# Differential attention: the 112 steps of seven projected chunks laid evenly over all 32 units

### Which function is being tuned?

```python
h = rmsnorm(x, norm_w) @ w_in                      # 1024 x 1024 times 1024 x IN_COLS
(qa, ka, va, ga, qb, kb, vb, gb, qc, ...) = jnp.split(h, offsets, axis=-1)

def probs(qb, kk):                                 # one block of 128 queries, one of two maps
    sc = jnp.einsum('bqhd,bkhd->bhqk', qb, kk).astype(jnp.float32) * scale + bias
    return jax.nn.softmax(jnp.where(valid, sc, NEG), axis=-1)

a = probs(q1b, k1) - lam * probs(q2b, k2)
return jnp.einsum('bhqk,bkhd->bqhd', a.astype(v.dtype), v)
```

### What was edited?

The 112 steps are laid over all 32 units: unit n does the steps from 112n/32 to 112(n+1)/32, rounded down, that is three and four steps in turn. A half of 8 steps now ends in an even or an odd unit, and a unit can hold the end of one half and the beginning of the next. In such a unit the ending part is projected ahead of the turn, as before, the beginning part after the values of the unit before, and the copy out of the ended half stands ahead of the high part on ScalarE. Splits and loads of the chunks follow the first unit at which the slot of the weights is free. The last half ends in unit 31 instead of unit 27.

```diff
--- before.py
+++ after.py
@@ -881,13 +881,30 @@
         fill = Filler(nc, sig, ring, w_feat, xh, xl, [fb], FIRST_OF["diff"], FIRST_OF["swa"], feat_dram, gate_dram)
         block = ctx.enter_context(nc.Block())
 
-        def half_at(n):
-
-            u = LEAD + n // 2
-            return (u, range(4 * (n % 2), 4 * (n % 2) + 4)) if u < fill.halves else None
-
-        def split_at(n):
-            return (n + 7) // 4 if n % 4 == 1 and n < UN - 4 else None
+        STEPS = KT * (fill.halves - LEAD)
+
+        def step_of(n):
+            return STEPS * n // UN
+
+        def steps_at(n):
+
+            parts = []
+            for t in range(step_of(n), step_of(n + 1)):
+                u = LEAD + t // KT
+                if not parts or parts[-1][0] != u:
+                    parts.append((u, []))
+                parts[-1][1].append(t % KT)
+            return parts
+
+        def ended_at(n):
+            return [u for u, ks in steps_at(n) if ks[-1] == KT - 1]
+
+        def crosses(n):
+            return len(steps_at(n)) > 1
+
+        SPLIT_AT = {}
+        for j in range(2, fill.halves // 2 + 1):
+            SPLIT_AT[next(n for n in range(1, UN) if step_of(n) >= 2 * KT * (j - 2))] = j
 
         def scale_of(u):
             c = FIRST_OF["diff"] + u // 2 - QC
@@ -905,10 +922,10 @@
                 if pos == 1 and 1 <= h < A_H - 1:
                     sp.wait_ge(scored, 2 * NT * h)
                     load_a_stacks(sp, a_dram, stacks, h + 1, a_stack_in[(h + 1) % 2])
-                if half_at(n) and n % 2 == 1:
-                    fill.store(sp, half_at(n)[0])
-                if split_at(n):
-                    fill.load(sp, split_at(n) + 1)
+                for u in ended_at(n):
+                    fill.store(sp, u)
+                if n in SPLIT_AT:
+                    fill.load(sp, SPLIT_AT[n] + 1)
 
         @block.scalar
         def _(act):
@@ -943,15 +960,19 @@
                 h, pos = n // NT, n % NT
                 if n + 1 < UN:
                     exponential(n + 1, 0)
+                if crosses(n):
+                    for u in ended_at(n):
+                        fill.copy_out(act, u, scale_of(u))
                 high_part(n)
-                if half_at(n) and n % 2 == 1:
-                    fill.copy_out(act, half_at(n)[0], scale_of(half_at(n)[0]))
+                if not crosses(n):
+                    for u in ended_at(n):
+                        fill.copy_out(act, u, scale_of(u))
                 if n + 1 < UN:
                     exponential(n + 1, 1)
                 if pos == 0 and h >= 1:
                     write_out(h - 1)
-                if split_at(n):
-                    fill.split_high(act, split_at(n))
+                if n in SPLIT_AT:
+                    fill.split_high(act, SPLIT_AT[n])
             write_out(A_H - 1)
 
         @block.vector
@@ -1005,8 +1026,8 @@
                     mix(n + 1)
                 if n + 2 < UN:
                     add_bias(n + 2, 1)
-                if n >= 1 and split_at(n - 1):
-                    fill.split_low_on_vector(dve, split_at(n - 1))
+                if n - 1 in SPLIT_AT:
+                    fill.split_low_on_vector(dve, SPLIT_AT[n - 1])
 
         @block.tensor
         def _(pe):
@@ -1049,11 +1070,13 @@
             for n in range(UN):
                 if n + 2 < UN:
                     scores(n + 2, 0)
-                if half_at(n):
-                    fill.project(pe, *half_at(n))
+                ending, *beginning = steps_at(n)
+                fill.project(pe, *ending)
                 turn(n)
                 if n >= 1:
                     values(n - 1)
+                for part in beginning:
+                    fill.project(pe, *part)
                 if n + 2 < UN:
                     scores(n + 2, 1)
             values(UN - 1)
```

### What does the profiler show before the change?

The page is one execution under the profiler, slowest core; times in us unless marked ns, Lnnn a source line. Parts: engine busy times, 40 slices in busy tenths (PEclk is TensorE's granted clock), DMA queues, the critical chain, the costliest instruction groups (busy, mean ns, idle before and its releaser), DMA issues. The chain is left out here.

```text
span 819.7 us, 15621 instructions
## 1 busy us (share of the span) xinstructions
PE 746.2 (91%) x5980; PEld 643.5 (79%) x5980; DVE 539.4 (66%) x1256; ACT 420.8 (51%) x981; POOL 193.5 (24%) x121
## 2 busy tenths in 40 slices
PE   4699998998999999688979999898999999799996
PEld 4599876786778777567868878787999999678885
DVE  4786222053788889747737897799999999823332
ACT  5745121122556565437733322597999999722121
POOL 3663100000000000011133421534258543222220
PEclk9899999899999999779987989899999999999999
DMA  8610547154234421171144321500001111124431
GB/s 314 206 58 1 203 134 188 69 180 117 58 108 105 128 66 53 40 189 62 54 123 127 104 78 40 128 18 2 2 3 53 54 53 54 50 92 144 155 102 52
DMA packets 34091, 77.14 MB, mean 94 GB/s; under 512 B 5472, under 2 KB 14048, under 8 KB 33376
## 3 DMA queue, kind: packets, MB, share of 16 engines
q1 hardware_dynamic: 34016, 76.13, 30.8%
HBM read 57.77 MB, written 18.35 MB: 93 GB/s over the span
## 5 line engine op out<-in xcount | busy, mean ns | idle before, releaser
L1683 ACT ACTIVATE n_probs<-n_probs,n_negated_max 128x640 f32<-128x640 f32 (+7 forms) x128 | 94.9, 741 | 19.9 <-DVE n_negated_max L1743 18.9
L1752 DVE SCALAR_TENSOR_TENSOR n_probsT_low<-n_turned,n_probsT_high 128x512 f16<-128x512 f32 (+3 forms) x192 | 94.4, 520 | 14.4 <-ACT n_probsT_high L1693 12.3
L164 POOL TENSOR_TENSOR w_and_keys_low<-w_raw,w_and_keys_high 128x1024 fp32r<-128x1024 f32 x7 | 16.8, 2395 | 307.1 <-ACT w_and_keys_high L149 306.9
L825 PE MATMUL n_turned<-identity,n_probs 128*128 128x128 f32 x528 | 81.1, 278 | 3.8 <-ACT n_probs L1683 3.0
L1693 ACT ACTIVATE n_probsT_high<-n_turned 128x512 f16<-128x512 f32 (+3 forms) x192 | 80.9, 457 | 2.9 <-PE n_turned L825 2.3
L1887 PE MATMUL n_scores<-w_and_keys_high,stacks 128*128 128x256 f32 (+2 forms) x192 | 74.9, 390 | 3.7 <-DVE n_negated_max L1743 1.8
L825 PEld LDWEIGHTS n_turned<-identity,n_probs 128*128 128x128 f32 x528 | 61.1, 142 | 12.5 <-ACT n_probs L1683 9.2
L1888 PE MATMUL n_scores<-w_and_keys_low,stacks 128*128 128x256 f32 (+2 forms) x192 | 62.0, 333 | 0.0
L2082 PE MATMUL o_acc<-stacks,o_yT_high 128*128 128x512 f32 x128 | 51.3, 401 | 3.4 <-POOL o_yT_low L2055 3.4
L929 ACT ACTIVATE a_probsT_high<-a_turned 128x512 f16<-128x512 f32 (+3 forms) x48 | 21.8, 489 | 61.0 <-PE a_turned L825 61.0
L180 PE MATMUL a_projected<-xT_high,w_and_keys_high 128*128 128x512 f32 x128 | 51.5, 403 | 0.7 <-ACT staged L189 0.7
(11 more groups left out here) (278 smaller groups left out, 2181.2 us busy)
## 6 DMA issues: line engine op xcount, KB each, us to landing
w_raw<-in_w_feat SPq DMA_DIRECT2D x23, 512.0 KB, 4.1
stacks<-a_parts SPq DMA_DIRECT2D x48, 128.0 KB, 4.2
features<-staged SPq DMA_DIRECT2D x22, 256.0 KB, 4.3
s_raw<-features SPq DMA_DIRECT2D x18, 256.0 KB, 4.2
branches_b_c<-in_x SPq DMA_DIRECT2D x8, 512.0 KB, 3.9
silu_gates<-staged SPq DMA_DIRECT2D x16, 256.0 KB, 2.1
gatesT<-silu_gates SPq DMA_DIRECT2D x8, 512.0 KB, 5.5
keys_and_w_out_raw<-in_w_out SPq DMA_DIRECT2D x4, 1024.0 KB, 5.1
```

The lines of the kernel that those rows point to most:

```text
L825: mm = nc.tensor.transpose(dst[:, j, :], src[:, c:c + P], ident[:, :])
L1683: nc.scalar.activation(pr[:, n % PS, 0:w], pr[:, n % PS, 0:w], ACT.Exp, scale=-1.0, bias=nmax[:, hb % 4, qt:qt + 1], accum_out=sums[:, hb ...
L1752: nc.vector.scalar_tensor_tensor(out=ptl[:, g % GS, 0:k, :], in0=tp[g % TS][:, 0:k, :], scalar=PSCALE, in1=pth[:, g % GS, 0:k, :], op0=ALU ...
```

### How fast was the old version?

| what | before |
|---|---|
| median of three runs | 816.32 us (812.95 to 817.93) |
| the profiled execution: its own time | 821.46 us |
| the profiled execution: span | 819.7 us |
| TensorE (PE) busy | 746.2 us, 91% |
| VectorE (DVE) busy | 539.4 us, 66% |
| ScalarE (ACT) busy | 420.8 us, 51% |
| first and last matmul of the phase's projection | 190.0 and 331.2 us |
| last turn of the phase (unit 31) starts | 348.2 us |
| mean granted TensorE clock | 0.957 |
| a store of a half, from issue to landing (median) | 4.3 us |

### What was predicted before the run?

TensorE and the softmax chain were taken to limit together, in the last four units the chain alone. The terms -3.5 - 1.8 + 0.7 + 2.8 = -1.8 us took 816.3 to 814.5 us, range 809.5 to 819.

### Did it help?

Change in run time: +1.1%.

The changed kernel takes 823.21 us (median of 12 runs, 820.22 to 828.08) against 814.63 us for the kernel before in the same comparison (12 runs, 809.47 to 818.73). The ratio is 1.0111 with a 95% interval of 1.0078 to 1.0143, so the change costs 6.4 to 11.6 us, 9.0 us in the middle. The forecast was a fall of 1.8 us, from the 816.3 us of three runs to 814.5 us, and 819 us at most.

What follows compares the result with a forecast made beforehand.

Steps and rivals of the forecast that it cites:

- The early units give back a third of 9.8 us, 3.5 us off.: Units 0 to 27: 9.8 us of PE work moves out; DVE has little free, so a third, 3.5 us, comes off.
- In the tail the clock stays up, 1.8 us off, and 0.7 us on for the last unit.: Last four units: full clock shortens turns, 1.8 us off; PE's steps exceed the waits, last unit keeps 0.7 us.
- The late last store, 2.8 us on.: Phase end: last store leaves with the last unit, lands in 4.3 us, next phase's loads wait: 2.8 us on.
- The way to the other side: Early units, chain-bound, give nothing; copies out add 0.3 us in a dozen units; 820 us; slower by over 1%: 0.07.

### Why was the prediction wrong?

**The main cause.** The forecast was no change (814.5 us); the kernel became 1.1% slower (823.21 against 814.63 us). The main cause is ten units in which one half of a projection ends and the next begins. There the beginning steps stand behind the turn: PE waits for the mix without work, and in four of the units six steps then pile up in front of the next turn. With the 112 steps over the same 32 units but in shares that never cross a half (4, 4, 4, 4, 3, 3, 2), the kernel took 817.75 us, ratio 1.0022 (0.9995 to 1.0049) instead of 1.0111, and units 0 to 31 took 139.6 us instead of 144.2. With the next phase's loads not held in both, the same shares brought the ratio from 1.0075 to 0.9984. The step that failed is one that the prediction left out: it read the split of a unit's steps only as a move of copies on ScalarE, and put the changed order on PE at nothing. The four units with six steps are numbers 2 and 18 (7.4 us each, 4.5 before) and 9 and 25 (5.9 us each, 5.1 to 5.2 before).

**Much of it is the clock.** In the stretches 200 to 220 and 280 to 300 us, those of units 2 and 18, the mean granted clock fell to 0.91, behind waits of 1.9 and 2.0 us for the mix; in both traces of the kernel before it stood at 1.00 from 200 to 330 us. In the trace with the loads not held, the clock stayed full at unit 2, which took 5.87 us instead of 7.42, and fell at unit 9, which took 7.52 instead of 5.93. So one such fall costs about 1.6 us, and two of them 3.1 us of the 4.6 by which the traces of the changed kernel and of the one without crossing units differ in the phase (144.2 less 139.6); the other 1.5 us are waiting and piled-up steps. How often the falls come is not known: one also came in one trace without a crossing unit (unit 16, 7.37 us instead of 5.77) and not in the other. The Trainium skill, page "TensorE: Matmul & The Clock Gate", "Part 1: The HAM clock gate", names two states, 1.2 and 2.4 GHz, and says that "activity releases the throttle". The traces agree: in windows that lie inside one level the clock is at 0.50 or 1.00, and in the kernel before it came back (0.50, then 0.91) while PE was busy 4.00 of 4 us, from 352 to 360 us.

**"The early units give back a third of 9.8 us, 3.5 us off."** This step failed, even apart from the crossing. Without crossing units the turn of unit 0 to the turn of unit 28 took 128.1 us against 128.9 before: 0.8 us for 9.8 us less work of PE. PE's busy time from 200 to 334 us fell from 128.0 to 122.6 us, while DVE's stayed at 114.2 (114.6). The chain of exponential, mix, turn and high part mostly sets the pace, and a third was a guess from DVE's free share, which says nothing of how long the chain of one unit is. Part of the gain may also have been lost to the moved split of a chunk's weights: unit 16 took 5.77 us instead of 4.44, 1.3 us more, as PE waited 1.09 us for the maximum behind the split on VectorE. No run puts that split elsewhere. That the chain is so near could have been read in the kernel before, where the mix ends just as PE comes to the turn (unit 25: 321.94 and 322.26 us).

**"In the tail the clock stays up, 1.8 us off, and 0.7 us on for the last unit."** The clock did stay up (1.00 from 338 to 342 us instead of 0.50), and the waits for the mix fell from 7.3 to 0.6 us. But turn 28 to turn 31 took 11.1 us instead of 11.6: half a microsecond. The chain took nearly as long at the full clock, with the projection between. And the half clock was not avoided but moved: before it lay from 336 to 357 us, across the tail and the next phase's first projection, which waits for its loads anyway; after, it lay from 366 to 376 us, behind a stretch in which PE had run out of projection and waited, and in which the next phase's own units begin. All the variants with a filled tail show the half clock there, and that phase's units took 45.3 to 46.2 us in them instead of 44.7 (45.9 in the changed kernel).

**"The late last store, 2.8 us on."** The mechanism was right, and the size about right. The loads of the next phase went out 2.6 us after its start, when the last store had landed. With those loads freed of the last stores the changed kernel took 819.32 us, ratio 1.0075 instead of 1.0111, 2.9 us, and the kernel without crossing units 0.9984 instead of 1.0022; each alone is hardly clear of noise, the two together are. The traces show less: 1.8 and 1.0 us up to the next phase's first turn.

**The way to the other side**, with a chance of 0.07 for slower by over 1%, was put as copies out that delay the high part by 0.3 us in each of a dozen units, 820 us in all. Its own terms, with nothing from the early units, add up to more: -1.8 + 0.7 + 2.8 + 3.6 = 5.3 us, 821.6 us, which is outside the stated range. Slower was right, the mechanism was not shown, and no run moved the copies alone: in unit 2 the copy ran from 213.85 to 214.43 us, before the turn at 214.76, and ScalarE then idled 1.02 us before the high part.

The sum from the traces: 4.6 us for crossing units with their two falls of the clock, 2.7 us up to the next phase's first turn (1.8 of them went with the loads freed), 1.2 us in the next phase's units, and 0.9 us back from the even spread itself (139.6 against 140.5). That is about 7.5 us of the measured 9.0 (6.4 to 11.6), where the forecast had -1.8.

What stays open: the stretch from the last turn of sliding-window attention to the first score of native sparse attention took 98.0 us in the trace of the changed kernel and 101.2 and 105.2 us in two traces of the kernel before. This favours the change by 3.2 us or more, and no run isolates it. With it the trace of the changed kernel is only 5.5 us longer than the second one of the kernel before (818.4 and 812.9 us). But that one was an execution near its median (814.7 us) and this one the fastest of its twelve, 3.0 us under its median, so what makes the usual execution of the changed kernel slower than its traced one was not seen. Whether the beginning steps could stand behind the turn at no cost with a second accumulator was not tried.

### What carries over to other kernels?

Filling is worth what it does while the main chain waits: keep all of it ahead of the wait, and cut it so that no unit of the chain holds the end of one piece and the beginning of the next, above all when both share one accumulator (with both ahead of the wait, PE waited 12.5 us for it here). Before work is evened out, look whether the crowded units are bound by that work or by their chain; here 9.8 us less work of PE gave 0.8 us. Look also at what moves along: the split of one chunk's weights came to stand ahead of a maximum that PE waits for, in a unit that took 1.3 us more. Whoever moves the last piece of work towards the end of a phase moves its store as well, so the next phase's first wait should name only the stores that it reads.

### What was not expected of the hardware?

Two waits of PE of about 2 us, in stretches of 20 us in which it was busy 17.58 and 16.68 us, were followed by half the clock, at about 1.6 us each; the same wait in another execution (1.87 us before unit 2) was not. Without such waits (0.64 and 1.09 us) the half clock fell once too, again in one execution and not in another. A filled tail did not save the half clock either: it returned 14 us into the next phase (352.2 to 366 us). A single profiled execution can also mislead by its span: two of the same kernel differed by 6.8 us (819.7 and 812.9), 4.0 of them in one stretch of about 100 us, while the stretches that the change touches agreed within 0.1 us.
